# Token scaling, an earlier key and value projection and a re-ordered loop in a sharded decoder layer

## The chip, the cores and the metric

The kernel runs on all 8 cores of one Trainium2 chip (trn2), two dies of four cores. Each core does its share and no core waits for another. The metric is the device time of the slowest core, in microseconds. The kernel before was run three times: 810.78, 816.27 and 859.14 us, median 816.27.

## The reference, cut to what matters

One layer of a decoder: adaptive norm, one input projection into five parts (q, k, v of a stick-breaking attention with 8 heads of 64, and u, v of a gating unit over chunks of 128 tokens), output projection, and a gated MLP with a short convolution. There are 2048 prompt tokens, and 8 samples of 4 tokens with 8192 cached ones each.

```
mod = (silu(c) @ w_ada + b_ada)          # shift1, scale1, gate1, shift2, scale2, gate2
h = rms_norm(x, norm1_g) * (1 + scale1) + shift1
q, k, v, u, vg = split(h @ w_in)
q = rms_norm(q, q_norm_g);  k = rms_norm(k, k_norm_g)
o_sb = stick_breaking(q, k_all, v_all, ...)       # a product over later keys, key by key
u = gelu(u);  vn = rms_norm(gelu(vg), v_norm_g)
o_mlp = chunk_spatial_gate(u, vn, w_s, b_s)
x = x + gate1 * (concat(o_sb, o_mlp) @ w_out)     # then the MLP with norm2, w_up, w_down
```

## The kernel before, in words

Core c owns two blocks of 128 prompt tokens, c and 15 - c, and one sample. To attend from them it walks over 17 slots of keys (NSLOT), of which 16 (NPROJ) are projected from tokens on this core and the last is read back. Tiles hold features on partitions and tokens along the free axis. There are three stages, each a block in which the five engines (TensorE, VectorE, ScalarE, GpSimd, and SyncE for transfers) run their own instruction lists and meet by semaphores; the block's end is a barrier of all engines.

**Setup** (`project`, L240 to L739). The modulation's first third, shift1 and scale1, is a matmul of the condition with 8 MB of `w_ada` (`modulation_rows`, L222); `add_turned` and `set_gain` (L230, L237) make the shift and the gain out of it. Then come q of the own tokens (L495, first half), u (L495, second half), the gate input vg of four blocks (L527), and with these the sample's v, k and vg (L515 to L517, four or five columns). The k and v weights are multiplied by the gain and split into a high and a low part (L388, L642), since every projection in the loop is three matmuls in a fast float form, high by high, low by high, high by low (`project_block`, L211 to L213). At the end the keys of block 0 are projected (K0) with the gate's products among them.

**Loop** (`attend`, L746 to L1264). TensorE's order in step j is: keys of block j (K), `scores` of slot j-1 (L860 to L887), `values` of slot j-2 (L920, L923), values of block j (V), the halo product (L929), the turn of the new keys (L972), the turn of the weights of slot j-1 (L895 to L901), and a piece of the remaining modulation (`condition`, L222). Between the scores of a slot and its weights' turn ScalarE makes two sigmoids of each score (L1040, L1041), VectorE runs a scan over the keys (L1126) and GpSimd multiplies (L1254). The keys' own chain runs through VectorE (L1144, L1148, L1162) and ScalarE (L1024, L1046). VectorE also chooses queries (L1089, L1091) and copies new values out (`take_values`, L1100). GpSimd fetches four pages of cached keys and four of cached values per step by indirect transfers (L1231). In slots 1 to 7 either of the two own blocks may be the one that a key belongs to, so the values are taken twice, once per block (`vab`), as 128 columns.

**Feed-forward** (`feed_forward`, from L1265) is not touched.

## Time and profile before

| | us |
|---|---|
| Median of 3 runs (lowest, highest) | 816.27 (810.78, 859.14) |
| The profiled execution's own time | 811.11 |
| Its span on the slowest core, 7 | 809.4 |
| Spans of the other cores | 772.8 to 803.2 |
| TensorE busy on core 7 | 735.6 (91%) |
| VectorE, ScalarE, GpSimd busy | 416.2, 349.2, 324.6 |
| Setup ends, loop ends on core 7 | about 152, about 568 |

The profiled execution is taken on the slowest core. Busy times of engines overlap, so they are read against the span and not added up. TensorE is busy nearly all the time, but its granted clock is not always full: in a stretch at 0.81 the same matmul takes 1/0.81 as long.

### The profile page before, as it was taken

To read this page: it belongs to the slowest core of one execution; us is meant where nothing else is said; L and a number is where in the kernel's file an instruction comes from. 1 tells how busy PE (TensorE), PEld (TensorE's weight loads), DVE (VectorE), ACT (ScalarE), POOL (GpSimd) and SP (SyncE) were. 2 spreads that over 40 slices of the span, in tenths; PEclk is the share of its full clock that TensorE was granted. 3 is DMA by queue.
4 is the path that set the end of the run, shared out by engine and by line. 5 is a ranking of instruction groups with operands and counts; after the bars stand their busy time and mean duration, and the time that the engine had idled before them with its cause. 6 is when DMAs were issued, how large, how long until landed. Compare 5 with 4: busy or idle time off the path is not lost. (4 is left out here: it accounts for less than half of the span.)

```text
span 809.4 us, 14429 instructions; the slowest of 8 cores (772.8 to 809.4 us)
## 1 busy us (share of the span) xinstructions
PE 735.6 (91%) x4909; PEld 580.9 (72%) x4909; DVE 416.2 (51%) x685; ACT 349.2 (43%) x595; POOL 324.6 (40%) x266
## 2 busy tenths in 40 slices
PE   3689998999989998999999999788969999998998
PEld 1167435776766776767767667466859999998998
DVE  0203746564566556444565444346556677778320
ACT  1143557343244344234443433324656666664430
POOL 0020200332454335455444445535544766653530
PEclk9778886688899999999999999698888999999999
DMA  8978010456654466655555655432634466554640
GB/s 256 302 241 312 28 78 28 164 176 208 209 167 167 163 232 235 218 168 187 173 170 181 209 156 183 143 117 86 200 137 156 159 183 194 177 164 145 183 144 21
DMA packets 36490, 137.95 MB, mean 170 GB/s; under 512 B 5682, under 2 KB 7602, under 8 KB 32452
## 3 DMA queue, kind: packets, MB, share of 16 engines
q1 hardware_dynamic: 26020, 102.95, 38.3%
q0 software_dynamic: 10400, 34.09, 13.6%
q8 instruction: 41, 0.67, 0.3%
q14 instruction: 29, 0.24, 0.1%
HBM read 131.06 MB, written 5.95 MB: 169 GB/s over the span
## 5 line engine op out<-in xcount | busy, mean ns | idle before, releaser
L125 POOL TENSOR_TENSOR k_w_lo<-k_raw,k_w_hi 128x1024 fp32r<-128x1024 f32 (+1 forms) x47 | 112.1, 2390 | 65.3 <-ACT k_w_hi L117 65.1
L1254 POOL TENSOR_TENSOR s_stop<-s_stop,s_left 128x512 f32<-128x512 f32 x34 | 55.1, 1641 | 173.0 <-ACT s_stop L1041 162.4
L117 ACT ACTIVATE k_w_hi<-k_raw 128x1024 fp32r<-128x1024 f32 (+1 forms) x76 | 78.1, 1035 | 58.9 <-PE f_pB L1397 45.5
L1231 POOL DMA_INDIRECT a_kpage<-in_cache_k,a_page_rows x64 | 62.9, 983 | 73.5 <-POOLq L243 58.2
L1395 PE MATMUL f_pB<-a_in_parts,k_w_hi 128*128 128x264 f32 x312 | 90.1, 289 | 0.6 <-PEq L746 0.6
L1396 PE MATMUL f_pB<-a_in_parts,k_w_hi 128*128 128x264 f32 x312 | 89.1, 286 | 0.0
L1397 PE MATMUL f_pB<-a_in_parts,k_w_lo 128*128 128x264 f32 x312 | 89.0, 285 | 0.0
L1126 DVE TENSOR_TENSOR_SCAN s_left<-s_go,s_seed 128x516 f32<-128x516 f32 (+1 forms) x51 | 64.3, 1315 | 30.2 <-ACT s_go L1040 30.0
L1024 ACT ACTIVATE s_ksq<-s_kraw 128x512 f32<-128x512 f32 x16 | 10.1, 630 | 149.0 <-DVE s_kraw L1144 148.9
L1231 POOL DMA_INDIRECT a_vpage<-in_cache_v,a_page_rows x64 | 61.9, 967 | 23.5 <-issue 17.0
L125 DVE TENSOR_TENSOR k_w_lo<-k_raw,k_w_hi 128x1024 fp32r<-128x1024 f32 (+1 forms) x29 | 46.8, 1617 | 44.3 <-ACT k_w_hi L117 44.3
L1395 PEld LDWEIGHTS f_pB<-a_in_parts,k_w_hi 128*128 128x128 f32 x312 | 59.5, 191 | 1.0 <-issue 0.8
L1396 PEld LDWEIGHTS f_pB<-a_in_parts,k_w_hi 128*128 128x128 f32 x312 | 59.5, 191 | 0.1
L1397 PEld LDWEIGHTS f_pB<-a_in_parts,k_w_lo 128*128 128x128 f32 x312 | 59.2, 190 | 0.0
L211 PE MATMUL a_pK<-k_w_hi,a_x_parts 128*128 128x512 f32 x128 | 55.0, 430 | 2.8 <-DVE a_x_parts L182 2.4
L211 PE MATMUL s_pV<-k_w_hi,a_x_parts 128*128 128x512 f32 x128 | 53.5, 418 | 0.3 <-PEq L243 0.3
L212 PE MATMUL a_pK<-k_w_hi,a_x_parts 128*128 128x512 f32 x128 | 52.3, 409 | 1.4 <-issue 1.4
L213 PE MATMUL a_pK<-k_w_lo,a_x_parts 128*128 128x512 f32 x128 | 52.5, 411 | 0.4 <-issue 0.3
L212 PE MATMUL s_pV<-k_w_hi,a_x_parts 128*128 128x512 f32 x128 | 51.4, 402 | 0.0
L213 PE MATMUL s_pV<-k_w_lo,a_x_parts 128*128 128x512 f32 x128 | 51.4, 401 | 0.0
L1574 DVE SCALAR_TENSOR_TENSOR f_conv<-f_pB,k_vec,f_conv 128x258 f32<-128x258 f32 x66 | 31.9, 484 | 22.0 <-ACT f_tail L1475 18.2
L211 PEld LDWEIGHTS a_pK<-k_w_hi,a_x_parts 128*128 128x128 f32 x128 | 25.6, 200 | 21.7 <-issue 17.4
(333 smaller groups left out, 1791.5 us busy)
## 6 DMA issues: line engine op xcount, KB each, us to landing
k_raw<-in_w_up SPq DMA_DIRECT2D x44, 512.0 KB, 4.4
k_raw<-in_w_ada SPq DMA_DIRECT2D x16, 1024.0 KB
k_raw<-in_x_slots SPq DMA_DIRECT2D x16, 512.0 KB, 5.6
k_raw<-in_x_rows SPq DMA_DIRECT2D x16, 512.0 KB, 5.7
k_raw<-in_w_down SPq DMA_DIRECT2D x16, 512.0 KB, 4.4
p_wkv<-in_w_kv SPq DMA_DIRECT2D x4, 1024.0 KB, 14.2
k_raw<-in_w_out SPq DMA_DIRECT2D x8, 512.0 KB, 5.4
k_raw<-in_w_down SPq DMA_DIRECT2D x8, 384.0 KB, 3.3
```

What stands on the lines that cost most here:

```text
L117: act.activation(k["w_hi"][:, u % SPLIT, 0:n], k["raw"][:, u % RAW, 0:n], ACT.Copy).then_inc(k["stream"]["hi_ready"], 1)
L125: eng.tensor_tensor(k["w_lo"][:, u % SPLIT, 0:n], k["raw"][:, u % RAW, 0:n], k["w_hi"][:, u % SPLIT, 0:n], ALU.subtract).then_inc(done, 1)
L211: pe.matmul(bank[:], hi, at["w_hi"][:, kt, cols], start=kt == 0, stop=False)
L212: pe.matmul(bank[:], lo, at["w_hi"][:, kt, cols], start=False, stop=False)
L213: last = pe.matmul(bank[:], hi, at["w_lo"][:, kt, cols], start=False, stop=kt == KT - 1)
L1126: dve.tensor_tensor_scan(back(left), back(go), back(seed), 0.0, ALU.mult, ALU.add).then_inc(scanned, 1)
L1231: pool.indirect_dma_start(out=to[:, t % 2, g, :], out_offset=None, in_=a[table], in_offset=bass.IndirectOffsetOnAxis(ap=at["page_rows"][:, ...
L1254: pool.tensor_tensor(x, x, left[:, UNITS[u], 1:SC], ALU.mult).then_inc(w_ready, 1)
L1395: pe.matmul(to[:, 0:wide], wh, hi[:, kt, :], start=start, stop=False)
L1396: pe.matmul(to[:, 0:wide], wh, lo[:, kt, :], start=False, stop=False)
L1397: last = pe.matmul(to[:, 0:wide], wl, hi[:, kt, :], start=False, stop=end)
L1574: dve.scalar_tensor_tensor(cv, to[:, i:i + NC], cols(t, V_CW + 2 * FT * i), cv, ALU.mult, ALU.add).then_inc(tapped, 1)
```

## The change

Five things change together.

1. The gain is no longer multiplied into the k and v weights but into the tokens: GpSimd does it for each block (`scale_tokens`), and the weights are only split.
2. The scale half of the first modulation is computed first, the shift half later. Each is 4 MB, loaded in four pieces of 1 MB into buffers that afterwards take the k and v weights.
3. Keys of blocks 0, 1 and 2 and values of blocks 0 and 1 are projected in setup, into five banks: K0, V0, K1, V1, K2. V2 follows in the loop's first step. The sample's k, v and vg are computed as 128-column products in four column groups, for k and v with both weight parts.
4. In the loop K runs three slots ahead and V two. The loop begins with the scores of slot 0. A step is now: scores of s, values of s-1 with the halo product, V of block s+2, turn of the keys of s+2, turn of the weights of s, condition, K of block s+3. The last blocks' K and V come later (`keys_at`, `turned_at`, `values_at`).
5. The values are summed into one bank, even heads to the lower 64 partitions and odd heads to the upper, without `vab`; VectorE (`part`) keeps the sum of the first own block in `first_sum` and it is subtracted at the end.

```
+def scale_tokens(pool, k, at, j):
+    ...
+    x = tokens_at(at, j).rearrange("p (t q) -> p t q", q=P)
+    pool.tensor_tensor(x, x, k["gain"][:, 0, :, 0:1].to_broadcast([P, KT, P]), ALU.mult).then_inc(at["x_scaled"], 1)
+def take_keys(dve, at, j, bank):       # sum_keys, normalize_keys: the same instructions as before
+    dve.wait_ge(at["k_done"], j + 1)
+    dve.wait_ge(at["x_inverted"], j + 1)
+    ...
+    dve.scalar_tensor_tensor(at["kraw"][:], bank[:], at["x_rstd"][:, j:j + 1], at["shift_w"][:, K_COLS], ALU.mult, ALU.add).then_inc(at["kraw_ready"], 1)
+def keep_values(dve, at, j, bank):
+    dve.wait_ge(at["v_done"], j + 1)
+    dve.wait_ge(at["x_inverted"], j + 1)
+    dve.scalar_tensor_tensor(at["vraw"][:, j % 3, :], bank[:], at["x_rstd"][:, j:j + 1], at["shift_w"][:, V_COLS], ALU.mult, ALU.add).then_inc(at["v_ready"], 1)
 project, SyncE:
-            sp.dma_start(place[0], a["w_ada"][0, 0]).then_inc(ada_loaded[0], 16)
-            sp.dma_start(h[:], a["x_own"]).then_inc(x_loaded, 16)
+            for n in range(ADA_PIECES):
+                sp.dma_start(quarters[n], a["w_ada_first"][1, n]).then_inc(quarter_loaded[n], 16)
+                ...
+            sp.dma_start(at["xT"], a["x_slots"][0]).then_inc(at["xT_loaded"], 16)
+            sp.dma_start(at["xr"], a["x_slots"][1]).then_inc(at["x1_loaded"], 16)
+            for n in range(ADA_PIECES):
+                sp.wait_ge(ada_done, 2 * n + 2)
+                sp.dma_start(quarters[n], a["w_kv"][n].rearrange("p t c -> p (t c)")).then_inc(quarter_loaded[n], 16)
 project, TensorE:
+            for kt in range(KT):
+                modulate(0, kt)
+            turn_modulation(0)
+            for kt in range(KT):
+                pe.wait_ge(at["lo_ready"], kt + 1)
+                pe.wait_ge(w_lo_ready, kt + 1)
+                k_last = block_product(pe, at, 0, kt, k_banks[0], K_COLS)
+                v_last = block_product(pe, at, 0, kt, v_banks[0], V_COLS)
+            project_block(pe, at, 1, k_banks[1], K_COLS).then_inc(at["k_done"], 1)
+            sum_own(0)
+            project_block(pe, at, 1, v_banks[1], V_COLS).then_inc(at["v_done"], 1)
+            ...   # modulate(1, kt), sum_own(1)
+            project_block(pe, at, 2, k_banks[2], K_COLS, lambda kt: turn_modulation(1) if kt == 2 else None).then_inc(at["k_done"], 1)
+            ...   # sample k and v, queries, turn_keys 0, sums, gates, turn_keys 1, sample gate, upper(0..3) with the gate's products
 attend, TensorE:
+            def condition(n):
+                pe.wait_ge(v_ready, max(j for s, j in values_at.items() if s <= n) + 1)
+                ...
-                for h in range(H):
-                    rows = slice(0, P) if dual(s) else half(int(s > 0))
-                    v = vab[:, s % 2, h, :] if dual(s) else vraw[:, s % 2, h * HD:h * HD + HD]
-                    pe.matmul(pO[h // 4][rows, h % 4 * P:h % 4 * P + P], v, wT[:, unit_of(h) * P:unit_of(h) * P + P], ...)
+                for h in range(H):
+                    pe.matmul(pO[half(h % 2), h // 2 * P:h // 2 * P + P], vraw[:, s % 3, h * HD:h * HD + HD], wT[:, unit_of(h) * P:unit_of(h) * P + P], ...)
+            for s in steps:
+                if s < NSLOT:
+                    scores(s)              # for s = 0 with pe.wait_ge(filled, 7) ahead of the page scores
+                if s:
+                    values(s - 1)
+                if s in values_at:
+                    project_values(s, values_at[s])
+                if s in turned_at:
+                    turn_keys(pe, at, turned_at[s], pK, ident)
+                if s < NSLOT:
+                    turn(s)
+                if s < PIECES:
+                    condition(s)
+                if s in keys_at:
+                    project_keys(keys_at[s])
 attend, VectorE, one step:
+            take_keys, sum_keys (turned_at[s]); add_piece(s - 1); normalize_keys; invert_tokens(s + 3)
+            scan(s)
+            part(s - 1)                    # for s = 1 to 8
+            choose(s + 1)                  # for s = 0 to 6
+            split_lower(s + 3); sum_tokens(s + 4)
+            keep_values(values_at[s])
+            copies of the turned weights
 attend, ScalarE, one step:
+            square_keys, root_keys (turned_at[s]); root_tokens(s + 3)
+            the sigmoids of s
+            split_upper(s + 3); square_tokens(s + 4); keep_keys(turned_at[s]); copy of the turned weights
 attend, GpSimd:
+            pool.memset(...)               # six, then
             load_pages("cache_k", at["kpage"], 1, kp_loaded)
             pool.memset(k["mod_acc"][:], 0.0).then_inc(filled, 1)      # the seventh of filled
+            for s in range(NSLOT):
+                if s + 3 < NPROJ:
+                    scale_tokens(pool, k, at, s + 3)
+                ...   # the two products of L1254, then pages of keys, pages of values
```

The engines' step lists are written as calls here where the diff has one `if` each; the order is the diff's.

## Rows read from the trace of the kernel before

**Rows 1.** Spans and mean granted TensorE clock of three cores.

```profile
core 0: 794.1 us, clock 0.893
core 3: 772.8 us, clock 0.932
core 7: 809.4 us, clock 0.914
```

**Rows 2.** Windows, core 7: us, busy of five engines, PEclk, DMA share, GB/s.

```profile
0.00:20.00 20.00, 6.96 (x30) 3.46 (x31) 1.95 (x6) 3.42 (x3) 1.05 (x9) 1.00 0.87 254
20.00:42.00 22.00, 13.44 (x63) 4.77 (x62) 4.85 (x3) 2.85 (x3) 0.00 (x0) 0.77 0.93 304
53.00:130.00 77.00, 74.34 (x232) 40.79 (x232) 35.78 (x67) 39.25 (x56) 10.49 (x10) 0.82 0.38 138
214.00:480.00 266.00, 251.43 (x1845) 187.50 (x1843) 144.27 (x219) 105.17 (x165) 122.01 (x111) 0.99 0.58 191
```

**Rows 3.** Windows, core 0, a stretch of the loop.

```profile
242.00:398.00 156.00, 156.00 (x1028) 117.73 (x1027) 81.58 (x126) 59.32 (x93) 66.89 (x60) 0.81 0.65 194
```

**Rows 4.** TensorE in order of time, core 7: start, duration, line, tiles, count [idle before].

```profile
45.16 17.23 PE L495 MATMUL p_bank<-a_own,a_vpage 128*128 128x264 f32 x62 [2.72 <-DMA a_vpage<-in_w_qug]
...
95.50 0.69 PE L515 MATMUL a_out_bank<-p_place,p_s_in 128*4 128x512 f32 x1
...
99.82 8.69 PE L527 MATMUL p_bank<-p_place,a_own 128*128 128x512 f32 x16
...
133.55 0.52 PE L211 MATMUL a_pK<-k_w_hi,a_x_parts 128*128 128x512 f32 x1 [2.44 <-DVE a_x_parts L182]
...
151.98 0.77 PE L211 MATMUL s_pV<-k_w_hi,a_x_parts 128*128 128x512 f32 x1 [0.32 <-PEq L243]
...
168.27 0.44 PE L860 MATMUL a_out_bank<-a_bias_rows,a_ones_rows 96*128 96x512 bf16 x1
...
173.68 0.55 PE L211 MATMUL s_pV<-k_w_hi,a_x_parts 128*128 128x512 f32 x1
...
180.10 0.70 PE L972 MATMUL a_pK<-k_const,s_kraw 128*128 128x128 f32 x4
```

**Rows 5.** The same view, core 3, one step of the loop at full clock.

```profile
259.62 0.39 PE L860 MATMUL a_out_bank<-a_bias_rows,a_ones_rows 96*128 96x512 bf16 x1
...
261.68 1.08 PE L882 MATMUL s_pX<-a_kpage,a_q_sample 128*32 128x128 f32 x32
...
263.84 2.05 PE L920 MATMUL s_pO<-s_wT,s_vab 128*128 128x128 f32 x16
...
274.90 0.63 PE L972 MATMUL a_pK<-k_const,s_kraw 128*128 128x128 f32 x4 [1.55 <-DVE s_kraw L1162]
...
276.62 1.07 PE L222 MATMUL s_pV<-k_raw,k_cT 128*32 128x512 f32 x8
...
283.20 0.39 PE L860 MATMUL a_out_bank<-a_bias_rows,a_ones_rows 96*128 96x512 bf16 x1
```

**Rows 6.** VectorE in that step, core 3.

```profile
264.09 0.49 DVE L1089 TENSOR_SCALAR s_q_sel<-k_catT,k_flags 128x512 f32<-128x512 f32 x1 [6.83 <-PE s_pX L887]
...
265.35 0.74 DVE L1144 SCALAR_TENSOR_TENSOR s_kraw<-a_pK,a_x_norm,a_shift_w 128x512 f32<-128x512 f32 x1
267.04 0.69 DVE L1148 TENSOR_REDUCE s_k_sum<-s_ksq 128x8 f32<-128x512 f32 x1 [0.95 <-ACT s_ksq L1024]
...
268.88 3.80 DVE L1126 TENSOR_TENSOR_SCAN s_left<-s_go,s_seed 128x516 f32<-128x516 f32 x3 [0.89 <-ACT s_go L1040]
...
278.49 1.22 DVE L182 TENSOR_TENSOR a_x_parts<-k_raw,a_x_parts 128x1024 fp32r<-128x1024 f32 x1
```

**Rows 7.** ScalarE in that step, core 3.

```profile
266.89 1.28 ACT L1040 ACT_TABLE_LOAD   x1
```

**Rows 8.** GpSimd, core 7: the loop's start; and the page's row of its 1024-wide products.

```profile
159.41 0.96 POOL L1246 MEMSET k_mod_acc<- 128x1024 f32 x1
...
L125 POOL TENSOR_TENSOR k_w_lo<-k_raw,k_w_hi 128x1024 fp32r<-128x1024 f32 (+1 forms) x47 | 112.1, 2390 | 65.3 <-ACT k_w_hi L117 65.1
```

More of the change, by code:

```diff
@@ L397, in _ @@
+            square_keys(act, at, 1)
             for f in range(HP):
@@ new lines, in _, with sum_own @@
+            pe.wait_ge(at["lo_ready"], split_of(1))
+            project_block(pe, at, 1, k_banks[1], K_COLS).then_inc(at["k_done"], 1)
+            def sum_own(half):
+                pe.wait_ge(filled, 3)
+                pe.wait_ge(squared, half + 1)
+                for t in range(4):
+                    last = pe.matmul(pb[5][:, 0:NT], k["ones"][:], sq[:, t * NT:t * NT + NT], start=half == 0 and t == 0, stop=half == 1 and t == 3)
+                last.then_inc(summed, 1)
+            sum_own(0)
@@ new lines, in _ @@
+            pe.wait_ge(hs_ready, 4)
+            for n in range(2):
+                for kt in range(KT):
+                    for part in ("w_hi", "w_lo"):
+                        for g in range(G):
+                            cols = slice(DSB * n + g * P, DSB * n + g * P + P)
+                            last = pe.matmul(pb[3][group(g), n * P:n * P + P], s_in[:, kt, :], at[part][:, kt, cols].bitcast(F32),
+                                             start=kt == 0 and part == "w_hi", stop=kt == KT - 1 and part == "w_lo")
@@ new lines, in _, with queries @@
+            last.then_inc(s_done, 1)
+            pe.wait_ge(rooted, 1)
+            pe.wait_ge(mod_ready, 3)
+            def queries(f):
+                if f >= 2:
+                    pe.wait_ge(q_taken, f - 1)
+                for kt in range(KT):
+                    if f == 0:
+                        pe.wait_ge(h_ready, kt + 1)
+                    last = pe.matmul(pb[4 + f % 2][:, 0:NT], wq[:, kt, f * P:f * P + P], h[:, kt, :], start=kt == 0, stop=kt == KT - 1)
+                last.then_inc(q_done, 1)
@@ new lines, in spread_shift @@
+            def spread_shift(n):
+                pe.wait_ge(s_taken, 1)
+                if n:
+                    pe.wait_ge(shift_kept, 1)
+                for g in range(G):
+                    row = ident[:, 32 * g + TS:32 * g + TS + 1].to_broadcast([P, P])
+                    last = pe.matmul(pb[3][:, g * P:g * P + P], row, s_kv[:, n * P:n * P + P], start=True, stop=True)
+                last.then_inc(shift_done, 1)
+            pe.wait_ge(q_loaded, 16)
+            queries(0)
+            queries(1)
@@ new lines, in _, with upper @@
+                    last.then_inc(sg_done, 1)
+            def upper(f):
+                if f >= 2:
+                    pe.wait_ge(u_ready, f - 1)
+                for kt in range(KT):
+                    last = pe.matmul(pb[6 * (f % 2)][:, 0:NT], wu[:, kt, f * P:f * P + P], h[:, kt, :], start=kt == 0, stop=kt == KT - 1)
+                last.then_inc(u_done, 1)
+            pe.wait_ge(u_loaded, 16)
+            pe.wait_ge(at["kT_ready"], 1)
+            pe.wait_ge(q_rooted, HP)
+            upper(0)
@@ new lines, in _ @@
+            pe.wait_ge(ws_ready, G + 1)
+            pe.wait_ge(vn_step, 4)
+            pe.wait_ge(g_ready, 3)
+            for g in range(G):
+                last = pe.matmul(pb[4][:, g * P:g * P + P], vn[:, 3, g * P:g * P + P], wsT[:, g, :], start=True, stop=True)
+            last.then_inc(mixed, 1)
+            upper(1)
+            pe.wait_ge(sg_step, 2)
+            pe.matmul(pb[2][:, 0:G * TS], s_gate[:], ws_first[:], start=True, stop=True).then_inc(mixed, 1)
+            pe.wait_ge(s_ready, 1)
@@ L577, in _ @@
+            last.then_inc(mixed, 1)
+            upper(3)
         @block.vector
```

1083 lines of the change are left out of this document (552 added, 531 removed).

## The prediction, made before the changed kernel ran

> **What bounds the kernel now.** I read the spans and clocks first: the slowest core, 7, takes 809.4 us, a fast one 772.8, and their mean clocks differ by 0.02 only [rows 1]. The reader is to see there that the slowest core is not simply the one with the lowest clock. Next, the windows. In the first 42 us TensorE of core 7 is busy for 20.4, and transfers run at 254 and 304 GB/s: the start is bound by the modulation's weights. After that TensorE is busy all the time, 74 of 77 us from 53 to 130, at a granted clock of 0.82; from 214 to 480 it is busy for 251 of 266 at 0.99 [rows 2]. So the setup and the loop are bound by TensorE's work, and it counts what that work costs and whether a chain of the other engines is later than it. Core 0 ran from 242 to 398 at 0.81 without a gap [rows 3].
>
> Last, one step of the loop at full clock on core 3, 259.62 to 283.20, 23.58 us long. TensorE waits once, 1.55 us, for the normalised keys [rows 5]. The chain of the other engines is nearly as long as TensorE's own work, and this is what I build the loop's sum on.
>
> **The change, part by part.** *Setup, until the first scores.* Before, the scores of slot 0 start at 168.27 on core 7, with K0, V0 and K1 projected [rows 4]. Now:
> - The scale half (4.2 MB), two token blocks, small tables and the k and v weights (4.2 MB) are 9.8 MB ahead of the last weight piece. By the two rates they have landed at 20 + (9.8 - 5.1)/0.304 = 35.5 us [rows 2]. Copy, subtraction (1.22 for 1024 columns, [rows 6]) and the last six products end K0 and V0 at about 41. These products come in bursts, so I add 2.5 for a lower clock, as it was 0.77 with half-busy TensorE [rows 2]: 43.5.
> - The work before from 45.16 to 151.98 is 106.8, less 5.1 of waits and less K0 (6.4, as V1 took from 173.68 to 180.10) is 95 [rows 4]. To it come K1, V1 and K2 (19.2), the sums of squares and the second modulation half (about 10.5, which ran before 45 us until now), the turns of keys and the shift (2), and the sample. The sample took 4.3 per half, 8.6 [rows 4]; it is now 160 products of 128x128, and 16 such took 1.01 at full clock, 1.25 at 0.81 [rows 5], so 12.5, 3.9 more. The gate's small products no longer lie between those of K0, at a clock below 0.7; I take 4 off. Together 126.6; I take 125.
> - Waits: the second modulation's path in the middle of K2 (2), the head sums behind ScalarE's and GpSimd's squares of the previous blocks (5 to 6), the gates behind the scaling of those blocks (3). None is in the trace; 0 to 25 are the bounds, 10 my value, since I followed each through the other rows of setup. With 1.5 for the last gelu, product and barrier the scores begin at 43.5 + 125 + 10 + 1.5 = 180: **+11.7**, with V1 and K2 done besides.
>
> *What leaves the loop.* V1 and K2, 12.8, less one condition that has moved behind the scores (1.2): **-11.6**. The two terms cancel: projecting earlier only moves work.
>
> *The first step.* The page scores wait for `filled`, whose last memset stands behind four page loads on GpSimd. It ended at 160.37, 8.4 after TensorE passed the barrier at 151.98 [rows 4, 8]. Before, V0 and K1 covered it; now the scores reach it 2.4 after the barrier: **+6**.
>
> *The values.* They took 2.05 at full clock [rows 5] as 8 products that use all columns, or 64 columns on the same side. Now even and odd heads lie in different halves. The sample's keys in four column groups, 32 passes in 1.01 [rows 5], show that different groups run side by side, so half is left: -1.0 a step at full clock, -1.2 at 0.81. The bounds are 0 and that. The Trainium skill (TensorEngine Tiling (Array Packing), Key Properties) says that tiles run loads and products in parallel, but also that changing the mode drains TensorE. By the drain something of this 1.0 would be lost; the number of mode changes stays as it was, and the sum does not use it.
>
> *Does that gain reach the end?* At 0.81 yes. At full clock, counted from the scores' first product: TensorE is at the keys' turn after 15.28 - 1.55 - 1.0 = 12.7, through with the weights' turn at 14.4 [rows 5]. Then comes `condition`, which waits for `keep_values`. VectorE begins the keys at 0.5 and has their sums at 0.5 + 2.4 = 2.9 [rows 6]. ScalarE now takes the roots ahead of the sigmoids: a table load 1.28, two roots 0.5, a table load 1.28 [rows 7], and 0.75 to the scan: 6.9. Scan and last product 4.9 (11.8), `part` 0.7, choosing 1.26, the lower split and the sum of tokens 1.15 each, the values 0.75, hand-over 0.15: 16.9 [rows 6]. TensorE waits 2.5, and with 6.58 for condition and K [rows 5] the step is 23.5, as it was 23.58. The wait for keys has become one for values. Steps 2 to 6: **0**. Steps 7 and 8 have no choosing: 22.3 against 22.0, **+0.6**. Steps 9 and 10 have no `part` either: **+0.4**. Steps 0 and 1, still at 0.81, gain 1.2 each: **-2.4**.
>
> *The last steps.* Steps 11 to 16 and the last values gain 1.0 each, **-7**. Steps 12 and 13 have no V between scores and turn, so the scan is bare: TensorE is there at 6.7 and 7.2, the weights at 9 and 11.6, **+2 and +4.3** with hand-over; step 11 waits 0.5. Together -0.2.
>
> *GpSimd.* The tokens' scaling, 13 products of 128x1024, costs about 2.39 each; the broadcast operand is in no row, 2.39 to 3.3 (twice a 512-wide one) are the bounds [rows 8]. It starts when the page loads of the step before end, near the step's start, and the first weight product is wanted 8 us later: **0**. Without that cover it would be 2.4 a step.
>
> *Core 7's own gaps.* Its 251 of 266 busy [rows 2] leave 15 us of gaps, some of them ahead of scores without a partner in the trace. In steps 1 to 8 the new wait of 2.5 swallows part: I take **-6** (0 to -12).
>
> Sum: 11.7 - 11.6 + 6 + 0 + 0.6 + 0.4 - 2.4 - 0.2 - 6 = -1.5. The profiled execution took 811.1, so 809.6. The runs' median, 816.3, stands 5 above it. **Forecast: 809 us.**
>
> **The rivals.** *The loop stays bound by TensorE.* If values are copied out before the turn's end, steps 2 to 10 gain 2.5 and 1.2 of waits, some 15 to 18 us: **792**. For it: the order on ScalarE is nearer to the need. Against it: VectorE's list has 5 us of work between scan and values.
>
> *Setup is exposed.* Its chains over ScalarE, VectorE and GpSimd are new, with a table load at each change between gelu and root. If the waits are 25 and not 10, the first scores stand at 195, and the time is **825**, slower than before. It decides from first scores later than about 187 (no gain by any other term beyond 6). For it: 12 ordered hand-overs where there were long products. Against it: the queries and gates are 52 us of plain work that lets the rest catch up.
>
> *The clock stays low.* All cores were at 0.82 to 214 and core 0 again for 156 us [rows 2, 3]. If a denser start keeps all at 0.81 through the loop, nine steps at 24.5 instead of 23.5 or 22 (15 together) and 16 in the last six give **838**. The Trainium skill (TensorE: Matmul & The Clock Gate, Part 1) has a current limit that holds a die at 13/16 as long as three of its cores run dense products; by that rule it would be so, before too. The trace disagrees for most cores, which ran the loop at 0.99.
>
> *Setup is shorter.* With 5 less of waits and 8 less of work, or a wrong clock guess: **796**. That the projections move without effect is my forecast itself.
>
> **How the numbers follow.** Forecast 0.42 (800 to 819), TensorE-bound loop 0.24, exposed setup 0.16, low clock 0.08, shorter setup 0.10. The range 785 to 832 leaves out the low clock and a little at each end. About 2% (16 us) can be told from no change. Faster by more, under 800: 0.24 + 0.07 + 0.03 of the first = 0.34. Slower by more, above 832.6: the low clock and a third of the exposed setup, with 0.05 of what I have overlooked, 0.18. Within: 0.48.
>
> **What would show it.** First scores at 180 (170 to 190) in the changed trace; a 6 us gap ahead of the first page scores; values in 1.0; in steps 2 to 6 a wait of about 2.5 ahead of the condition put down to the values' copy, and steps of 23.5; steps 12 and 13 with a gap at the turn. I am wrong if steps at full clock take 21 us, if the first scores stand outside 170 to 190, or if the cores' clocks in the loop differ from before.

## The result, and the profile after

The changed kernel takes 822.76 us in the median of 12 runs (816.91 to 836.88), the kernel before 815.26 in 12 runs beside them (808.29 to 859.14). The ratio is 1.0107, 95% interval 1.0071 to 1.0143: about 1% slower, where I had forecast 809, slightly faster. Medians are of all runs; a ratio leaves out the runs in which one die was slower at a lower clock.

The profiled execution took 822.0. Spans and mean clocks of its cores:

```profile
core 3: 820.4 us, clock 0.894
core 4: 811.1 us, clock 0.859
core 7: 812.2 us, clock 0.862
```

The slowest core is now 3, which in the execution before was the fastest [rows 1]. Core 7, on which I had built the sum, came out at 812.2. That the sum, 809.6, nearly held for core 7 is luck: two things that it did not contain offset each other there. In the execution before, cores 4 to 7 lose time in the last step of the loop (22.9 to 24.5 us, where cores 0 to 3 take 15.9 to 18.5). In this one cores 0 to 3 lose it (21.3 to 24.4), and core 7 takes 17.0. At the same time the mean clock of core 7 is 0.862 and no longer 0.914. Windows of core 3 (columns as in [rows 2], with TensorE's weight loads, VectorE, ScalarE and GpSimd between):

```profile
53.00:130.00 77.00, 67.13 (x502) 48.89 (x501) 31.30 (x54) 24.20 (x43) 5.76 (x9) 0.77 0.45 145
214.00:480.00 266.00, 239.79 (x1818) 173.62 (x1816) 147.67 (x215) 109.92 (x173) 150.58 (x126) 0.97 0.61 186
480.00:640.00 160.00, 137.93 (x959) 111.24 (x958) 77.70 (x127) 68.14 (x127) 78.51 (x59) 0.77 0.48 156
```

In setup TensorE is busy for 67 of 77 us where it was busy for 74, in the loop for 240 of 266 where it was 251 [rows 2]. There are more gaps at both places. Slowest core against slowest core, between the same products of TensorE:

| Stretch | before, core 7 | after, core 3 | difference | forecast |
|---|---|---|---|---|
| start to the scores of slot 0 | 168.3 | 182.1 | +13.8 | +11.7 |
| to the feed-forward's first product | 400.0 | 392.5 | -7.5 | -13.2 |
| to the end | 241.1 | 245.8 | +4.7 | 0 |
| sum | 809.4 | 820.4 | +11.0 | -1.5 |

The waits of TensorE on core 3, summed over the span (waiting line, releaser: us in total, times, longest):

```profile
PE s_pV L321 <- issue: 15.3, 7, 2.4
PE s_pV L321 <- DVE a_vraw L305: 8.1, 4, 2.4
PE p_bank L587 <- DVE k_raw L760: 6.5, 1, 6.5
PE s_pX L1087 <- issue: 6.2, 9, 1.8
PE p_bank L235 <- DVE k_w_lo L787: 5.9, 1, 5.9
...
PE s_pX L1083 <- POOL k_mod_acc L1404: 5.0, 1, 5.0
...
PE p_bank L686 <- ACT p_rs L538: 2.8, 1, 2.8
...
PE p_bank L645 <- issue: 2.7, 1, 2.7
PE p_bank L601 <- DVE p_s_kv L771: 2.6, 2, 1.9
PE p_bank L690 <- ACT p_rs L538: 2.5, 1, 2.5
```

The products of `condition` (L321 with `s_pV`) wait 23.4 us in the loop. For four of these eleven waits the trace names the copy of the values (L305) as what ended them, for seven it names nothing; the experiments with VectorE's order decide that it is the copy. The first page scores (L1083) wait 5.0 for the memset. The two longest waits, L587 and L235, lie in the first 31 us, ahead of most of K0 and V0. Behind these, setup has waits of 1.9 to 2.8 us at the sample's products, the second modulation half and the head sums. One step of core 3 at full clock, first scores at 232.91, next at 257.99 (start, duration, engine, line, out<-in, idle before and its releaser; the products between are left out):

```profile
237.14 1.09 PE L1121 MATMUL s_pO<-s_wT,a_vraw 128*64 128x128 f32 x16
...
249.81 1.57 PE L321 MATMUL s_pV<-k_raw,k_cT 128*32 128x512 f32 x8 [2.44 <-issue]
...
251.31 0.79 PE L235 MATMUL a_pK<-k_w_hi,a_x_parts 128*128 128x512 f32 x1
...
252.76 0.63 PE L235 MATMUL a_pK<-k_w_hi,a_x_parts 128*128 128x512 f32 x1
...
254.57 0.39 PE L235 MATMUL a_pK<-k_w_hi,a_x_parts 128*128 128x512 f32 x1
```

The values take 1.09 where they took 2.05 [rows 5]. The condition then waits 2.44, and behind that wait the same product takes 0.63 before it is back at 0.39. Windows of 2 us of the same stretch (TensorE busy, granted clock, DMA share, GB/s):

```profile
246.00:248.00 2.00, 1.38 (x13) 1.00 0.76 164
248.00:250.00 2.00, 0.19 (x4) 1.00 0.74 221
250.00:252.00 2.00, 2.00 (x10) 0.56 0.93 270
252.00:254.00 2.00, 2.00 (x7) 0.59 0.83 242
254.00:256.00 2.00, 2.00 (x11) 1.00 1.01 388
```

The granted clock is still 1.00 (2.4 GHz) while TensorE waits, and falls to the lower of its two levels (1.2 GHz) when the work comes back, for some 3.5 us. This makes the step 25.1 us and not 23.5. VectorE's list in that step shows who is late:

```profile
243.60 1.00 DVE L1310 TENSOR_TENSOR s_stop<-s_stop,s_left 128x256 f32<-128x256 f32 x1 [0.17 <-DVE s_left L1306]
244.53 0.74 DVE L1279 SCALAR_TENSOR_TENSOR s_first_sum<-s_pO,k_flags,s_first_sum 128x512 f32<-128x512 f32 x1
245.19 0.49 DVE L1270 TENSOR_SCALAR s_q_sel<-k_catT,k_flags 128x512 f32<-128x512 f32 x1
245.78 0.75 DVE L1272 SCALAR_TENSOR_TENSOR s_q_sel<-k_catT,k_flags,s_q_sel 128x512 f32<-128x512 f32 x1
246.45 1.22 DVE L207 TENSOR_TENSOR a_x_parts<-k_raw,a_x_parts 128x1024 fp32r<-128x1024 f32 x1
247.59 1.21 DVE L218 TENSOR_REDUCE a_x_norm<-k_raw 128x1 f32<-128x1024 f32 x1
248.71 0.74 DVE L305 SCALAR_TENSOR_TENSOR a_vraw<-s_pV,a_x_norm,a_shift_w 128x512 f32<-128x512 f32 x1
```

TensorE had V ready at 245.6. The copy of the values (L305) comes behind five others: the first block's part (L1279), the two operations of the choice (L1270, L1272), the lower split (L207) and the sum of tokens (L218).

### The profile page after: what moved, and what is told of

Read it like the earlier page. It is cut to its first block and busy times, and to the rows that moved or that the text cites. A ratio compares the mean times of both kernels' runs of the same rounds, so it can differ in the third digit from the quotient of the medians.

```text
span 820.4 us, 15128 instructions; the slowest of 8 cores (809.3 to 820.4 us)
## 1 busy us (share of the span) xinstructions
PE 728.1 (89%) x5248; PEld 581.1 (71%) x5248; DVE 410.8 (50%) x667; ACT 343.4 (42%) x595; POOL 357.0 (44%) x285
## 5 line engine op out<-in xcount | busy, mean ns | idle before, releaser
L1552 PE MATMUL f_pB<-a_in_parts,k_w_hi 128*128 128x264 f32 x312 | 93.1, 298 | 0.6 <-PEq L956 0.6
L1553 PE MATMUL f_pB<-a_in_parts,k_w_hi 128*128 128x264 f32 x312 | 92.0, 295 | 0.0
L1306 DVE TENSOR_TENSOR_SCAN s_left<-s_go,s_seed 128x516 f32<-128x516 f32 (+1 forms) x51 | 65.2, 1329 | 23.3 <-ACT s_go L1225 18.6
L1390 POOL DMA_INDIRECT a_kpage<-in_cache_k,a_page_rows x64 | 67.0, 1046 | 15.4 <-issue 14.2
L265 ACT ACTIVATE a_ksq<-a_kraw 128x512 f32<-128x512 f32 x16 | 10.1, 629 | 136.9 <-DVE a_kraw L258 115.5
L1552 PEld LDWEIGHTS f_pB<-a_in_parts,k_w_hi 128*128 128x128 f32 x312 | 63.3, 203 | 1.1 <-issue 0.9
L1553 PEld LDWEIGHTS f_pB<-a_in_parts,k_w_hi 128*128 128x128 f32 x312 | 63.4, 203 | 0.2
L258 DVE SCALAR_TENSOR_TENSOR a_kraw<-a_pK,a_x_norm,a_shift_w 128x512 f32<-128x512 f32 x14 | 10.5, 751 | 96.6 <-PE a_pK L237 64.2
L235 PE MATMUL a_pK<-k_w_hi,a_x_parts 128*128 128x512 f32 x112 | 47.1, 421 | 0.0
L194 POOL TENSOR_TENSOR k_raw<-k_raw,k_gain 128x1024 f32<-128x1024 f32 x15 | 28.6, 1909 | 40.9 <-DVE k_gain L344 22.3
L235 PE MATMUL s_pV<-k_w_hi,a_x_parts 128*128 128x512 f32 x112 | 46.2, 413 | 0.0
L236 PE MATMUL a_pK<-k_w_hi,a_x_parts 128*128 128x512 f32 x112 | 45.5, 406 | 0.0
L237 PE MATMUL a_pK<-k_w_lo,a_x_parts 128*128 128x512 f32 x112 | 45.2, 403 | 0.0
L236 PE MATMUL s_pV<-k_w_hi,a_x_parts 128*128 128x512 f32 x112 | 44.9, 401 | 0.0
L237 PE MATMUL s_pV<-k_w_lo,a_x_parts 128*128 128x512 f32 x112 | 44.9, 401 | 0.0
```

What stands on the lines that cost most here:

```text
L194: pool.tensor_tensor(x, x, k["gain"][:, 0, :, 0:1].to_broadcast([P, KT, P]), ALU.mult).then_inc(at["x_scaled"], 1)
L235: pe.matmul(bank[:], hi, at["w_hi"][:, kt, cols], start=kt == 0, stop=False)
L236: pe.matmul(bank[:], lo, at["w_hi"][:, kt, cols], start=False, stop=False)
L237: return pe.matmul(bank[:], hi, at["w_lo"][:, kt, cols], start=False, stop=kt == KT - 1)
L1306: dve.tensor_tensor_scan(back(left), back(go), back(seed), 0.0, ALU.mult, ALU.add).then_inc(scanned, 1)
L1390: pool.indirect_dma_start(out=to[:, t % 2, g, :], out_offset=None, in_=a[table], in_offset=bass.IndirectOffsetOnAxis(ap=at["page_rows"][:, ...
```

## The experiments

They ran in five groups, each on one chip. In all tables a step is the time from a slot's first scores product to the next slot's. "The undisturbed die" means the four cores without the stalls that are told below: die 0 (cores 0 to 3) in groups 1, 3 and 5, die 1 in groups 2 and 4. On each chip it was the same die for every kernel.

**Group 1: order of two lists.** The kernel before once more, and three versions of the changed one. `keep_early` changes VectorE's order, `fill_early` GpSimd's, `both_early` has both:

```
 # VectorE, keep_early                       # GpSimd, fill_early
 scan(s)                                     +pool.memset(k["mod_acc"][:], 0.0)...
+split_lower(s + 3)                           load_pages("cache_k", at["kpage"], 1, kp_loaded)
+keep_values(values_at[s])                   -pool.memset(k["mod_acc"][:], 0.0)...
 part(s - 1); choose(s + 1)
-split_lower(s + 3)
 sum_tokens(s + 4)
-keep_values(values_at[s])
```

> The kernel before, unchanged, to see the spans and granted clocks of its eight cores in several executions. Theory A (the changed kernel pays with a further stretch at 0.81 of the clock, which the kernel before does not have on most cores): mean clocks of 0.91 to 0.93 on most cores, at most one pair of cores near 0.89, and slowest cores that are so by stalls of their own (spans 800 to 812 at a clock no lower than that of cores at 775). Theory B (the further stretch in the one profiled execution of the changed kernel was chance): executions in which four or more cores stand at 0.86, as in the changed kernel. Ratio to the kernel before 1.000.

> The changed kernel, with VectorE's list in a step reordered: after the scan comes the lower split, then the values' copy, and only then the first block's part, the choice of queries and the sum of tokens. Theory W (the values' copy, late behind those, is what the condition waits for, 2.4 us in each step at full clock): steps 2 to 6 at full clock fall from 23.5 to about 21.1 and steps 7 to 10 from 22.2 to about 21.2; 15 to 18 us off cores that run them at full clock, nothing at 0.81; as the cores at a mean clock of 0.86 stood at 812, the time falls from 822.8 to 811 to 815. Rival theory K (the wait only changes its name again: the normalised keys or the scan are next): steps of 22.8 or more and a time of 820 to 823.

> The changed kernel, with GpSimd's memset of the accumulators ahead of its four page loads. Theory W: the wait of 5.0 us ahead of the first page scores is all path; each core starts its scores of slot 1 some 4.5 to 5 us earlier and the time is 818. Rival theory: the scan and the weights' turn of step 0 wait for something else that is as late, and 0 to 2 us are left: 821 to 823.

> Both of these edits. Theory W: the gains add, 806 to 811, below the kernel before (about 815). Rival theory K: no more than the 5 us of the memset, 817 to 820. If the further stretch at 0.81 is due to how dense TensorE's work is (theory A), it stays or comes earlier, and the cores stand at mean clocks of 0.86 to 0.89 again.

| | median | profiled time | cores 0 to 3 | cores 4 to 7 |
|---|---|---|---|---|
| before (806.95 beside it) | 804.97 | 799.6 | 757.0 to 769.6 | 772.2 to 797.8 |
| keep_early | 809.72 | 798.1 | 754.9 to 764.1 | 788.7 to 796.6 |
| fill_early | 817.17 | 814.8 | 776.8 to 796.2 | 798.4 to 813.3 |
| both_early | 805.42 | 803.1 | 753.1 to 760.3 | 789.3 to 801.6 |

The mean clocks in these profiles were 0.94 to 0.96 for the kernel before and for `keep_early` and `both_early`, so neither clock theory fits. `keep_early`: steps 2 to 8 take 21.0 on every undisturbed core, where steps 2 to 6 took 23.5, theory W. The loop of core 1 from scores 0 to scores 16 takes 321.1, against 347.0 in the kernel before. The time does not follow: the slowest core of `keep_early` takes 796.6, that of the kernel before 797.8. `fill_early` missed its step: step 0 takes 26.3 to 28.2, no less than in `keep_early` (25.5 to 26.9) with the wait still there. The wait has moved on, as the rival had it: on core 0 the turn of the weights now waits 3.1 us for GpSimd's product and the condition 1.5. On top of `keep_early` the edit is worth 1.3 on core 0 (25.4 for 26.7). `both_early` takes 805.42, just under its range of 806 to 811, but it is not below the kernel before.

What I had not expected is the difference between the dies: 35 us between the medians of `keep_early`, at clocks of 0.961 and 0.956. Its steps 3 to 8 take 22.7 to 23.4 on die 1, its last step 24.6 to 26.4 where die 0 takes 14.7. The first products of a step on core 5 (TensorE, then VectorE) and the same VectorE instruction on core 3:

```profile
357.66 0.27 PE L1074 MATMUL a_out_bank<-a_kT,k_catT 64*128 64x128 f32 x1 [0.20 <-issue]
358.41 0.47 PE L1074 MATMUL s_pZ<-a_kT,k_catT 64*128 64x128 f32 x2 [0.48 <-issue]
358.74 0.75 DVE L258 SCALAR_TENSOR_TENSOR a_kraw<-a_pK,a_x_norm,a_shift_w 128x512 f32<-128x512 f32 x1 [7.62 <-remote]
```

```profile
366.44 0.75 DVE L258 SCALAR_TENSOR_TENSOR a_kraw<-a_pK,a_x_norm,a_shift_w 128x512 f32<-128x512 f32 x1 [5.35 <-PE a_pK L237]
```

On core 3 this instruction follows K's last product within 0.6 us. On core 5 K ended at 355.5 and VectorE started 3.3 us later, for no reason that the trace names, while TensorE issued single products with gaps. From 356 to 359 us the DMA engines were full, with the modulation's piece and the tokens (q1) and the gathered pages (q0) (packets, MB, share of the 16 engines):

```profile
q1 hardware_dynamic: 87, 0.62, 65.1%
q0 software_dynamic: 90, 0.31, 34.4%
```

**Group 2: gathers, values, work.** `no_pages` has `if t > 2: return` in `load_pages`, with TensorE's waits for the pages to match. `same_half` has `pO[half(0), ...]` for all heads, so that its sums of even and odd heads are mixed. `thin_loop` leaves out the third product in `block_product` for `j >= 3`.

> The changed kernel, unchanged, beside the others on one chip and with the spans of its eight cores. The reordered versions ran at mean clocks of 0.94 to 0.96, where the changed kernel had shown 0.86 to 0.89. Theory A (a further stretch at 0.81 belongs to the changed kernel): clocks of 0.86 to 0.89 on most cores, 820 to 824. Theory C (the granted clock belongs to the chip and the execution, not to the kernel): clocks of 0.93 to 0.96, steps 2 to 6 of 23.5 on every core, first scores at 168 to 175, and still a time about 1 to 1.5% above the kernel before of the same chip, since the longer setup and the wait for the values' copy are there at any clock.

> The changed kernel without the gathers of cache pages from slot 3 on (the slots' products run on old pages, so this part of the output is not computed). On one die the steps are 1 to 2.3 us longer than on the other and the last one 10 us, with TensorE, VectorE and ScalarE idle together for no reason that the trace names. Theory G (these stalls are the engines' own instruction fetches queueing behind gathers and bulk loads on the DMA engines): without gathers the steps of the two dies become alike within 0.5 us, the last step falls from 24 to 28 to about 15 to 18, and the time falls by 15 to 30 us. Rival theory H (gathers have no part in it; bulk loads, or the distance of one die to the memory, do it alone): the dies keep 20 us or more between them.

> The changed kernel with the values of odd heads in the same column half as those of even heads (the products are the same in number and shape, the sums of odd heads land on those of the even ones). Theory W: the group of 16 products takes about 2.05 us instead of 1.09; in steps 2 to 6 the 2.4 us wait ahead of the condition takes this in and the steps stay at 23.5; in steps 10 and on it counts, so the time rises by 4 to 8 us. Rival: the two halves never ran side by side, the group still takes 1.1 us and nothing changes (0 to 1). Second rival, TensorE-bound loop: 1.0 more in every step, 15 to 17 us more.

> The changed kernel with the third product (high part of the tokens with low part of the weights) left out of K and V of blocks 3 to 15, so that each of these projections is a third shorter (from 6.3 to 4.2 us at full clock at 262 ns less per product triple; precision is lost). Theory W (in steps 2 to 6 the condition waits for VectorE's list, whose length does not change): only K's part counts, steps of 23.5 become 21.4, and the wait ahead of the condition grows from 2.4 to about 4.4; the time falls by some 30 us. Rival theory P (the loop is bound by TensorE): both parts count, the steps become 19.3, and the time falls by 50 us or more.

Beside a kernel before of 804.55: the changed kernel 816.79, `no_pages` 783.33 (ratio 0.9746, 0.9619 to 0.9872), `same_half` 809.31 (1.0111, 0.9942 to 1.0280), `thin_loop` 810.03 (1.0046, 0.9982 to 1.0110). The dies of the changed kernel and of `no_pages`:

```profile
die 0 (median of its cores): 802.3 us, clock 0.942
die 1 (median of its cores): 779.7 us, clock 0.956
```

```profile
die 0 (median of its cores): 783.1 us, clock 0.941
die 1 (median of its cores): 778.6 us, clock 0.959
```

Theory C holds for the clock: 0.94 to 0.96, on this chip too. It missed in that not every step of 2 to 6 takes 23.5, as will be seen. Theory G holds in that the stalls come with the gathers: without them the difference between the dies is nearly gone, and the last step falls from between 25.0 and 27.9 on the stalled cores to 14.7. The undisturbed die gains only 1.1 in the median. That the engines wait for their instructions is not shown by this. The stalls are a cost of the gathers on one die, in both kernels (`before_pages_first` below has the kernel before).

Two more things can be read here. On the undisturbed die, where its clock was above 0.94, a core took 752 to 773 us in the kernel before (median 764) and 778 to 786 in the changed kernel (median 781). So the change costs some 17 us where there are neither stalls nor a low clock. And on the stalled die the changed kernel's steps 1 to 6 are as long as on the other, 23.5 or with a fall of the clock 24.9 or more, while without the wait they are up to 2.4 longer than the other die's (`keep_early`; in `fill_early`, on the same chip and with the wait, they are alike too). The wait hides the stall at the start of a step, and a stall takes the place of a wait that is mended. That is why the edits of group 1 shorten only the die that does not set the time.

`same_half` takes 1.96 for the values. Steps 2 to 6 stay at 23.5, as I said. Whether it is slower is not settled: in the profiles the loops are alike on cores 4 and 5 (346.6 and 343.3 for 346.0 and 343.1), but over all executions, again above 0.94, a core of the undisturbed die took 785 in the median and not 781. On die 1 the changed kernel has a fall of the clock (a step of 24.8 or more) in 11 of the 20 steps from 2 to 6, `same_half` in 3 of 20: its wait is 1.57 to 1.74 and not 2.44. What the last steps of the loop lose is won back there. `thin_loop` contradicts both theories: steps 3 to 6 take 24.0, longer than with a third more products. The wait of core 5 is close to the 4.4 of theory W, and behind it the clock falls (the condition's products take 1.93, not 1.06):

```profile
261.13 1.93 PE L323 MATMUL s_pV<-k_raw,k_cT 128*32 128x512 f32 x8 [4.24 <-DVE a_vraw L307]
285.10 1.94 PE L323 MATMUL s_pV<-k_raw,k_cT 128*32 128x512 f32 x8 [4.26 <-DVE a_vraw L307]
```

W's 21.4 took a block at 6.3 us, which is too long; with the 5.6 that it takes at full clock W gives 21.6. The 2.4 us that are missing stand behind the wait: condition and K take 7.1 us there, at a granted clock of 0.50 for the first 4, and by the durations at full clock they would take about 4.7 (an estimate). Less work for TensorE is worth nothing where it only widens a wait.

**Group 3: when the gathers start.** In `pages_first` GpSimd issues the key gathers of a step ahead of its two products. `before_pages_first` is the same move in the kernel before. `no_pieces` returns from `load_ada` for `n > 1`.

```
+if s + 2 < NSLOT:
+    pool.wait_ge(z_done, 3 * s + 3)
+    load_pages("cache_k", at["kpage"], s + 2, kp_loaded)
 for u in range(2):
     ...                                   # stop times left, for the turn
-if s + 2 < NSLOT:
-    ...                                   # the same three lines
```

> The kernel with both edits (values' copy early on VectorE, memset ahead of the page loads) once more, as the reference of this group. 800 to 806, with one die at 753 to 760 and the other at 789 to 802; ratio to the kernel before 0.99 to 1.00.

> Both edits, and the gathers of the cached keys moved ahead of GpSimd's two products in each step, so that they start some 5 us after a step's first scores and not after 14. Theory G (the gathers, bunched with the modulation piece and the tokens behind the condition, keep the DMA engines full into the next step's start, and there one die's engines wait for their instructions): the slower die's steps fall from 23.2 to 21.2 to 22, its last step from 26 to 15 to 22, and the time from about 803 to 775 to 792. Rival H (the traffic only shifts, and stalls elsewhere): 798 to 806. Rival L (GpSimd's products, now behind four gathers of 1.22 us each, end too late for the turn of the weights): the fast die's steps grow from 21.0 to 22 or more and it ends at 770 or later.

> Both edits, without 14 of the 16 loads of 1 MB for the modulation's pieces in the loop (its products run on an old piece, so the later modulation is not computed); gathers as they are. Theory G in its wide form (any transfer that fills the DMA engines at a step's start stalls one die): with a quarter of the step's traffic gone the transfers end before the next step, and the 40 us between the dies fall to 20 or less. Rival, the narrow form (only gathers do it): 30 us or more are left between them.

> The kernel before with only that move of the key gathers ahead of GpSimd's products. Theory G: here too the slower die gains, from 797 to 803 to 780 to 792, the fast die stays at 757 to 770. Rival L: the products come late, and as its steps have no slack at the turn it ends above 805.

This chip ran all kernels at a clock of 0.90, with a stretch at 0.81 from about 590 to 780 on every core. The kernel before takes 817.93; the median of its cores is 783 on die 0 and 805 on die 1.

| | median | ratio, interval | cores 0 to 3 | cores 4 to 7 |
|---|---|---|---|---|
| both_again | 823.01 | 1.0095, 1.0048 to 1.0143 | 774.5 to 782.2 | 806.8 to 821.1 |
| pages_first | 805.17 | 0.9783, 0.9697 to 0.9868 | 784.3 to 798.1 | 793.5 to 804.4 |
| no_pieces | 826.90 | 1.0091, 1.0039 to 1.0143 | 775.7 to 781.6 | 808.2 to 824.8 |
| before_pages_first | 798.20 | 0.9696, 0.9609 to 0.9783 | 785.5 to 791.1 | 785.1 to 797.7 |

`both_again` missed: both edits together do not beat the kernel before. In the median of its cores they shorten die 0, the undisturbed one, from 783 to 779 and lengthen die 1 from 805 to 815. `no_pieces` speaks for the narrow form: with 14 MB fewer by the bulk queue the dies stay 34 us apart. The tokens were still loaded, so it is shown that the gathers are needed for the stalls, not that they make them alone. In `pages_first` the stalled cores' steps fall from 23.3 to 21.0 on cores 5 and 7 and from 22.8 to 21.9 on 4 and 6, theory G; the time, 805, missed its range, since the chip is slower and the other die pays. There step 0 takes 30 and not 25.5, and cores 0 and 2 take 21.9 in each step. Rival L is right to that extent. In `before_pages_first` die 1 comes down from 805 to 791 in the median and die 0 goes up from 783 to 788, and it ends at 798.20, below the kernel before: theory G, and not rival L.

**Group 4: what was still open.** `after_pages_first` moves the gathers in the changed kernel without the other edits; `pages_second` has both edits and the gathers moved from step 1 on; `short_sample` has `for kt in range(1)` at the sample's keys and values, which are then not the right ones; `keep_middle` has the order scan, lower split, part, choice, values' copy, sum of tokens.

> The changed kernel with only the key gathers moved ahead of GpSimd's products, to set beside the kernel before with the same move (798.2 on another chip, 3.0% below its kernel before). Theory S (without the stalls of one die the change costs what an undisturbed core shows, 17 us of setup, and the wait with its falls of the clock takes back what V1 and K2 gave): all cores within 12 us of each other, and 12 to 20 us above the kernel before with that move, 808 to 820. Rival (the stalls were what the change suffered from): 798 to 803, as the kernel before with that move.

> Both edits, with the key gathers ahead of the products in all steps but the first, where they stay behind. In the version with all steps moved, step 0 took 30.5 us instead of 25.6. Theory: those 4.9 us come back whole, and the ratio to the kernel before is 0.972 instead of 0.978. Rival: step 0 is 25.6 again, but a later step takes the delay over: no change, 0.978.

> The changed kernel with 112 of the 128 products that the sample's keys and values take in setup left out (its k and v are those of an eighth of the channels). By 1.01 us for 16 such products at full clock, 7.1 us of TensorE's work go, 8.8 at 0.81. Theory (setup is bound by TensorE there): the first scores come 7 to 9 us earlier, at 162 to 165 instead of 171. Rival (the work covered a wait for the modulation or for the scaled tokens): the waits behind it grow and 0 to 3 us are left.

> The changed kernel with the lower split ahead of part and choice, and the values' copy right behind them, ahead of the sum of tokens: by VectorE's rows the copy ends 1.2 us earlier than in the changed kernel, and the condition waits 1.2 to 1.5 us instead of 2.4. Theory Q (a wait of 2.4 us is what lets the granted clock fall, one of 1.4 does not, as in the kernel with the values in one half): steps 2 to 6 of 22.3 to 22.5 in every step and core, no stretch at 0.5 behind the condition. Rival (the falls have nothing to do with the wait's length, but with the work in a step): steps of 24 and more are seen in some cores, as before.

Beside a kernel before of 799.72. `after_pages_first` takes 818.61 (ratio 1.0269, 1.0034 to 1.0503). The dies are alike and the time lies in its range, as theory S has it, but steps 3 to 6 take 25.6 to 27.3. VectorE's choice of queries on core 7:

```profile
261.46 0.74 DVE L1279 SCALAR_TENSOR_TENSOR s_first_sum<-s_pO,k_flags,s_first_sum 128x512 f32<-128x512 f32 x1
262.12 2.71 DVE L1270 TENSOR_SCALAR s_q_sel<-k_catT,k_flags 128x512 f32<-128x512 f32 x1
264.93 0.75 DVE L1272 SCALAR_TENSOR_TENSOR s_q_sel<-k_catT,k_flags,s_q_sel 128x512 f32<-128x512 f32 x1
```

```profile
262.38 2.15 POOL L1416 TENSOR_TENSOR s_stop<-s_stop,s_left 128x512 f32<-128x512 f32 x2
```

L1270 takes 2.71 and not 0.49, and ends when GpSimd's product has ended: the later product falls on it. On core 7 six of the seven choices overlap GpSimd's products by 2.1 or 2.2 us and take 2.3 to 2.7; the seventh has no overlap and takes 0.50. In the step shown the condition waits 3.28, and the granted clock behind it is 0.50 for 6 us. On core 0 the products fall on the second operation of the choice, L1272, which takes 2.98 and not 0.75. So the 818 is in part a price of the move and not of the change, and S's explanation of the size does not stand: its number came out by luck.

`pages_second` takes 778.63 (0.9766, 0.9647 to 0.9884), with 24.9 to 27.2 in step 0 where `pages_first` took 30, and a loop of 325 to 336 on the undisturbed die where that took 330 to 340: the 4.9 us come back in the loop. The ratio cannot show it, as its interval holds both 0.972 and 0.978. `short_sample` takes 801.03, with first scores at 159.1 to 164.8 where the other three have them at 167.6 to 177.4: some 9 to 12 us where 7 to 9 were forecast, so no wait takes up the time of the sample's products; why it is more than forecast stays open. `keep_middle` takes 812.19. On the undisturbed die steps 2 to 6 are 22.5 or 22.6 in all 20 cases, with waits of 1.42 to 1.57, as this one of core 4, and full clock behind them, theory Q:

```profile
242.63 1.07 PE L321 MATMUL s_pV<-k_raw,k_cT 128*32 128x512 f32 x8 [1.46 <-DVE a_vraw L305]
```

No sharp limit follows. On core 0 of `keep_middle`, a stalled one, the clock falls behind a wait of 1.39 us in step 9 and stays behind one of 2.21 in step 5. In `before_pages_first` one wait of 1.55 us was followed by products at the lower clock, and the next one, as long, was not. The kernel before pays for such falls too: in step 2 of `before_itself`, behind a wait of 1.91 us, the clock fell for 3.4 us on three of the four undisturbed cores.

**Group 5: the two best side by side.**

> The changed kernel with both edits and the key gathers ahead of GpSimd's products from the second step on, beside the next kernel on one chip. By the sums of undisturbed cores both stand alike: both edits ran at 753 to 760 where the kernel before ran at 752 to 770, and the move costs even cores 0.9 us in ten steps. Ratio to the kernel before 0.970 to 0.977, and within 0.5% of the other version. Rival: the earlier start of the projections is worth something once the stalls are gone, and this version is over 1% faster than the other.

> The kernel before with the key gathers ahead of GpSimd's products, beside the version above. Ratio to the kernel before 0.968 to 0.975.

Beside a kernel before of 806.16: `pages_second` 780.97 (ratio 0.9732, 0.9650 to 0.9813), `before_pages_first` 786.51 (0.9814, 0.9723 to 0.9906). Both beat the kernel before; the changed kernel did not run beside them. `before_pages_first` missed its range of 0.968 to 0.975. Between the two the 0.8% is within the intervals. It is more than the 0.5% that I allowed and less than the rival's 1%, so whether the change is worth keeping after these repairs stays open.

## Why the prediction was wrong

- **First scores at 180.** They start at 177.7 to 183.3: right in this execution. K0 and V0 end at 44.2, where I had 43.5. The waits were right there too: behind K0 and V0 core 3 shows 12, 1.7 of them at the barrier, where I had 10 and 1.5. At full clock the term of +11.7 was too small: in group 1 the first scores start at 147.8 to 158.3 in the kernel before and at 168.1 to 176.9 in `keep_early`, whose setup is the changed one, about +18. There the waits fell short: core 0 of `both_early` shows 20.
- **The first step, +6.** The wait is there with 5.03, but pricing all of it as lost time was wrong: without it (`fill_early`) step 0 gained nothing, and 1.3 with the values' copy mended.
- **Values in 1.0.** 1.09, right, and `same_half` shows that it comes from the two halves (1.96).
- **Steps 2 to 6 at 23.5 with a wait of 2.5 for the values' copy; 22.3 in steps 7 and 8.** The wait is right (2.44), and so are the steps behind which the clock stays up (23.5, 22.2). `keep_early` confirms the rival's place: with the copy first the loop is bound by TensorE at 21.0, the 24% rival, which only the order of one list kept away. What the forecast lacked is the clock behind such a wait, which was priced at nothing: some 1.5 us each in three of core 3's steps. The Trainium skill (TensorE: Matmul & The Clock Gate, HAM oscillation — how this bites in real kernels) tells of a kernel in which waits for transfers put each following tile at the lower clock. The trace agrees in part: here the wait is for VectorE, and the clock falls behind some of the waits only.
- **Core 7's own gaps, -6.** This step failed, and it decided the sign of the forecast: without it the sum is +4.5. Steps 2 to 8 took 168.8 us on core 7 before and take 167.4 on core 3 now. That is 1.4 less, where the forecast had 5.4 less (6 less for the gaps, 0.6 more in steps 7 and 8), and it is 4.0 of the 5.7 us by which the measured loop is short of the forecast's gain. Two things stand in its place. The wait does hide stalls at the start of a step (group 2), but falls of the clock behind it cost core 3 about 1.5 us in each of three of these steps. And the gaps are not core 7's own: they go with the gathers, sit on one die in both kernels, and stay where no wait hides them. The last step took 23.8 on core 7 and takes 24.4 on core 3. On core 7 the loop did get shorter (369.9 before, 356.8 now), but its die is not the stalled one in this execution, so this is no gain of the change. The rows that showed it were [rows 1]: 36.6 us between cores whose clocks differ by 0.02. I read them as a reason to distrust the clock, and not as the largest cost in sight.
- **What an undisturbed core shows.** With no stalls and no stretch at 0.81 my own terms say 11.7 - 11.6 + 6 + 0.6 + 0.4 - 0.2 = +6.9. Group 2 shows about +17: +18 in setup, and a loop from scores 0 to scores 16 of 343.1 to 346.0 where the kernel before took 342.5 to 347.0, no gain for a forecast of -4.8. So the change would be slower even without the gathers' stalls. One part of this is that V1 and K2 were priced at 0.81, as 12.8. At full clock a block takes 5.6 and not 6.4, so 1.6 of that gain was never there (the projection is 1.15 times as long at 0.81, not 1/0.81 = 1.23 times).
- **The last steps, -0.2, and the clock.** Core 7's steps 11 to 15 took 16.0, 20.6, 21.2, 17.5 and 17.0, mostly at 0.81, and core 3 ran at 0.77 from 480 to 640. The gaps at the turn are there in steps 12 and 13 (3.2 and 3.4 us on core 4 of `after_itself`). But even at full clock the five steps take 85.6 on that core, where those of the kernel before, 93.5 on core 2 of `before_itself`, less 11.6 and 0.2 make 81.7: the terms were 4 short. The feed-forward, priced at 0, took 4.7 more; without a long stretch at 0.81 the time from the scores of slot 16 to the end is 262.9 on the one core and 264.1 on the other, so this was the clock. It is the low-clock rival (8%), in part: cores 4 to 7 ran at 0.81 from about 210 to 360 and again from about 490 to 650, core 3 in the second stretch only. It is no chance of one execution, as in each of the twelve two or four cores have a mean clock below 0.87. On the other chips the kernels compared had alike clocks (0.94 to 0.96 for the changed kernel in group 2), so it is not the change alone either. That the chip does it is likely and not shown, as it is not known whether the two first profiles are of one chip.

## What to carry to other kernels

Where several cores run the same program, compare them first: a difference between cores at equal clock is a cost of its own, and work saved on the others buys nothing. Where TensorE is left waiting, put the operation that it waits for ahead in the other engine's list before taking work off TensorE; a wait can also cost clock behind it. Ask where in a step indirect transfers start: in both kernels here, starting the key gathers 4 to 9 us earlier in the step was worth 2 to 3% (in the changed kernel with the two edits).

## What the hardware showed

- On the undisturbed die the step showed a fall of TensorE's clock in 11 of 20 cases with a wait of 2.44 us, in 3 of 20 with 1.57 to 1.74 and in none of 20 with 1.42 to 1.57. With one of 4.2 to 4.4 the clock fell in every step of `thin_loop` from 2 to 6, for some 2.4 us more. In the kernel before it fell in 3 of 4 cases behind 1.91 us, and on a stalled core once behind 1.39 us.
- With indirect gathers in the loop, one die's cores lose 1 to 2.4 us at the start of most steps, where no wait hides it, and 7 to 13 in the last. TensorE and VectorE stall together, while gathers and bulk loads fill the DMA engines (34 and 65% on core 5 of `keep_early`). Which die it is differs between chips. That they wait for their own instructions is my reading and was not shown. The Trainium skill (Runtime: NRT & Kernel Launch, Instruction fetch mechanics) says that each engine fetches its instructions by a DMA queue of its own and that this is mostly hidden; the stalls disagree with the second part, if the reading is right.
- A one-input operation of VectorE (128x512) took 2.71 instead of 0.49 us while GpSimd multiplied, and a two-input one 2.98 instead of 0.75. The Trainium skill (VectorE: DVE Perf Modes, Two Vector instructions with no wait between them) has VectorE's second read interface shared with GpSimd; the rows fit it.
- The same kernel (both edits) ran at a mean clock of 0.90 on one chip and 0.96 on another, with all eight cores at work.
